# Paired attentions: first scores inside the last projection group, output tiles staged ahead, the key reload, two tap rounds and the table copy at other places

## The diff under test

In both paired attentions the first pair is scored inside the last projection group (three of four query blocks before its third tile, one before its fourth), and VectorE and ScalarE work on that pair ahead of the group's eviction. The tables of the first two pairs go to two free stage slots, since the eviction uses t. The dil projections run in the order q, v, k instead of q, k, v. The buffers of the low parts move, so that all four tiles of the first output group are staged into two stage slots and split before the attention ends; the second output group's tiles follow. The reload of the memory keys and values stands behind the first output group instead of ahead of it. The first two rounds of diagonals stand ahead of and behind values(1, 0) instead of behind values(1, 1). The copy that spreads the distance table in DRAM (skew) stands behind the pw2 groups instead of behind glu(1).

```diff
@@ schedule
         for g in range(2):
+            if after == "fox" and g:
+                do("keys_back", {})
             do("group", group_counts("add", tiles), "add", src, g, rhs, None, fresh and g == 0, tiles,
                at=g, bias=bias, row0=row0, after=after if g == 0 else None, since=since,
+               behind=after if g else None,
...
-    do("skew", {})
+    do("tables_out", {})
...
+    do("diag_hi_first", {})
     values(1, 0, UNIT_B, free=((part_lo, 0),))
+    do("diag_lo_first", {})
     taps(7)
     values(1, 1, UNIT_C, free=((psum_read, -1),))
-    do("diag_hi_first", {})
-    do("diag_lo_first", {})
...
     add("pw2", "mid", gain=gain("norm_mem_g"), bias="conv_pw2_b", since=KV["part_lo"])
+    do("skew", {})
...
-    groups("proj", "fox_wq", "h", "q", g=1, scale=HEAD_DIM ** -0.5, ahead=WO_AHEAD)
+    groups("proj", "fox_wq", "h", "q", g=1, scale=HEAD_DIM ** -0.5, ahead=WO_AHEAD, early="fox")
     do("attend", attention_counts("fox"), "fox")
-    do("keys_back", {})
     add("fox_wo", "q", gain=gain("norm_mem_g", 1), fresh=False, after="fox")
...
-    normed("proj", "dil_q", "h", "q", n=2, scale=HEAD_DIM ** -0.5)
+    normed("proj", "dil_q", "h", "q", scale=HEAD_DIM ** -0.5)
+    groups("proj", "dil_q", "h", "q", g=1, scale=HEAD_DIM ** -0.5, columns=True)
+    groups("proj", "dil_v", "h", "v", n=2, rows=TB)
     groups("proj", "dil_k", "h", "k")
-    groups("proj", "dil_k", "h", "k", g=1, columns=True)
-    groups("proj", "dil_v", "h", "v", rows=TB)
-    groups("proj", "dil_v", "h", "v", g=1, rows=TB, ahead=WO_AHEAD)
+    groups("proj", "dil_k", "h", "k", g=1, ahead=WO_AHEAD, early="dil")
     do("attend", attention_counts("dil"), "dil")
@@ SyncE, group
-                stage_at = stage[:, slot]
-                if after in ("fox", "dil") and j == WO_AHEAD:
-                    sp.wait_ge(weighed, b.at("weighed"))
-                sp.wait_ge(tile_lo, b.at("tiles", j - SLOTS + 1))
+                stage_at = stage[:, wo_stage(b, j, after)]
+                if after in ("fox", "dil") and j >= WO_AHEAD:
+                    sp.wait_ge(tile_lo, b.at("tiles", j - WO_AHEAD + 1))
+                elif behind in ("fox", "dil") and j < WO_AHEAD:
+                    sp.wait_ge(tile_lo, b.at("tiles", j - SLOTS + WO_AHEAD + 1))
+                else:
+                    if behind in ("fox", "dil"):
+                        sp.wait_ge(weighed, b.at("weighed"))
+                    sp.wait_ge(tile_lo, b.at("tiles", j - SLOTS + 1))
@@ GpSimd, attend (behind the last pair)
+            for j in range(WO_AHEAD, 4):
+                tile(j, kind)
@@ TensorE, group (before tile j == 2)
+                    if early == "mem":
+                        attention = attention_steps(4 - base)
+                        attention[0](0)
+                    else:
+                        attention = pair_steps(early, 4 - base)
+                        for i in SCORED[0:3]:
+                            attention[0](0, i)
+                if early in ("fox", "dil") and j == 3:
+                    attention[0](0, SCORED[3])
@@ ScalarE, group
+            if early in ("fox", "dil"):
+                load_tables, exps, _turned, _out = pair_steps(early, 4 - 4 * b.parity)
+                if early == "dil":
+                    act.wait_ge(skewed, 16)
+                for p in range(2):
+                    act.wait_ge(tile_lo, b.at("tiles", 2 + p + 1))
+                    load_tables(p)
...
+            if early in ("fox", "dil"):
+                for eo, i in EXPD:
+                    exps(0, eo, i)
@@ ScalarE, attend
-            for p in range(PAIRS + 2):
+            for p in range(1, PAIRS + 2):
+                if p == PAIRS:
+                    split_tiles(WO_AHEAD, 4 - WO_AHEAD, kind)
                 exps(p, EVEN, 0)
@@ VectorE, group
+            if early in ("fox", "dil"):
+                shift, over_sum, _turned, _out = pair_steps(early, 4 - base)
+                dve.wait_ge(tiles_used, b.at("tiles", 2))
+                for eo, i in SHIFTED:
+                    shift(0, eo, i)
+                for eo, i in SUMMED:
+                    over_sum(0, eo, i)
```

More of the change, by code:

```diff
@@ L487, in build_in @@
     WID = 1280
-    prob = [at(f"prob{i}", [P, WID], F32, R_H + i * 5 * KB) for i in range(4)]
+    prob = [at(f"prob{i}", [P, WID], F32, R_H + start * KB) for i, start in enumerate((0, 17, 5, 22))]
     stat = at("stat", [P, 3, 4 * TB], F32, region(12 * TB * 4))
     ident_r, mask_r = at("ident_r", [P, 2, P], F32R, R_ACC), at("mask_r", [P, 2, P], F32R, R_ACC + 1024)
-    pt_hi = [at(f"pt_hi{i}", [P, WID], F32R, R_H + (20 + 5 * i) * KB) for i in range(2)]
-    pt_lo_at = [[at(f"pt_lo{i}_{s}", [P, WID], F32R, at_slot + s * 4 * KB) for i, at_slot in enumerate((R_ST, R_W + 16 * KB))]
-                for s in (0, 2)]
+    pt_hi = [at(f"pt_hi{i}", [P, WID], F32R, R_H + start * KB) for i, start in enumerate((10, 27))]
+    pt_lo_at = [[(at(f"pt_lo0_{s}", [P, S], F32R, R_ST + (4 * s + 6) * KB),
+                  at(f"pt_lo1_{s}", [P, WID - S], F32R, R_ST + (4 * s + 3) * KB)),
+                 (at(f"pt_lo2_{s}", [P, S], F32R, R_H + 15 * KB),
+                  at(f"pt_lo3_{s}", [P, WID - S], F32R, R_ST + 4 * s * KB))] for s in (0, 2)]
+    t_first_at = [at(f"t_first{s}", [P, 4, S], F32, R_ST + 4 * s * KB) for s in (0, 2)]
     kv_parts = [part[:, :, :].bitcast(F32).rearrange("p a n -> p (a n)") for part in (km_hi, km_lo, vm_hi, vm_lo)]
@@ L499, in build_in, with free_slots, wo_stage @@
     pt_lo_m = [at(f"pt_lo_m{i}", [P, MB * S], F32R, R_MID + (12 + 8 * i) * KB) for i in range(2)]
-    def pt_lo_of(b):
-        first_free = (b.count["tiles"] + WO_AHEAD) % SLOTS
-        return pt_lo_at[first_free // 2]
+    def free_slots(b):
+        return (b.count["tiles"] + WO_AHEAD) % SLOTS // 2
+    def wo_stage(b, j, after):
+        slot, _v = loaded_at(b, j)
+        return (slot + 2) % SLOTS if after in ("fox", "dil") and j >= WO_AHEAD else slot
     operand = {"h": (h_hi, h_lo), "mid": (mid_hi, mid_lo), "q": (q_hi, q_lo), "k": (k_hi, k_lo),
@@ L646, in _, with group @@
             src_of[f"down2{layer}"] = plain(A["ffn_w_down_2"][layer])
-        def group(kind, src, g, rhs, dst, fresh, tiles, row0=0, first_group=False, after=None, **_):
+        def group(kind, src, g, rhs, dst, fresh, tiles, row0=0, first_group=False, after=None, behind=None, **_):
             nonlocal stage_at
@@ L699, in group, with tile @@
         def group(kind, src, g, rhs, dst, fresh, tiles, after=None, **_):
-            for j in range(2 if after else 0, tiles):
+            for j in range(0 if after is None else 2 if after == "mem" else tiles, tiles):
                 tile(j)
-        def tile(j):
+        def tile(j, after=None):
             slot, _v = loaded_at(b, j)
             pool.wait_ge(tile_hi, b.at("tiles", j + 1))
-            pool.tensor_tensor(w_lo[:, slot], stage[:, slot], w_hi[:, slot].bitcast(F32),
+            pool.tensor_tensor(w_lo[:, slot], stage[:, wo_stage(b, j, after)], w_hi[:, slot].bitcast(F32),
                                ALU.subtract).then_inc(tile_lo, 1)
@@ L806, in group @@
                         pe.wait_ge(keys_back, 64)
-                    attention = attention_steps(4 - base)
-                    attention[0](0)
+                    if early == "fox":
+                        pe.wait_ge(consts, 3)
+                    if early == "mem":
[7 more added lines that the diff above has]
+                    attention[0](0, SCORED[3])
                 if after:
@@ L1066, in pair_steps @@
             offs, widths, _keys, pt = attention_shape(kind)
-            pt_lo = pt_lo_of(a)
+            pt_lo = pt_lo_at[free_slots(b)]
             def scores(p, i):
@@ L1119, in weigh @@
                 for j, (col, tok) in enumerate(pt):
-                    for lhs, mov in ((v_hi, pt_hi), (v_hi, pt_lo), (v_lo, pt_hi)):
+                    hi = pt_hi[eo][:, col:col + S - tok]
+                    lo = pt_lo[eo][1][:, col - S:col - tok] if j else pt_lo[eo][0][:, :]
+                    for lhs, mov in ((v_hi, hi), (v_hi, lo), (v_lo, hi)):
                         last = pe.matmul(ps[0:rows, ob + 3, tok:S], lhs[:, j, p * P:p * P + rows],
-                                         mov[eo][:, col:col + S - tok], start=n == 0, stop=n == 3 * TB - 1)
+                                         mov, start=n == 0, stop=n == 3 * TB - 1)
                         n += 1
@@ L1142, in attend @@
                 return
-            attention = pair_steps(kind, 4 * b.parity)
             scores, turn, weigh, _a, _pairs = attention
[L1145 to L1151, removed]
+            for p in range(1, PAIRS):
                 for i in SCORED[0:3]:
@@ L1198, in _, with split_tiles @@
         b = Book(act)
-        def split_tiles(first, n):
+        def split_tiles(first, n, after=None):
             for m in range(first, first + n):
@@ L1208, in split_tiles @@
                 act.wait_ge(tiles_used, b.at("tiles", m - SLOTS + 1))
```

(32 more changed lines are left out.)

## The computation

```python
def conformer_conv(h, w_pw1, ...):                # first layer, taps of width 31
    u = h @ w_pw1 + b_pw1
    a, gate = jnp.split(u, 2, axis=-1)
    u = a * jax.nn.sigmoid(gate)
    u = lax.conv_general_dilated(u, w_dw ...) + b_dw
    u = jax.nn.silu(layernorm(u, ln_g, ln_b))
    return u @ w_pw2 + b_pw2

def fox_attention(h, w_q, w_o, k, v, c_bhs):      # 16 heads of 64, causal, in blocks of 128 queries
    s = jnp.einsum("bqhd,bkhd->bhqk", qi, k) * scale
    s = s + (ci[..., :, None] - c_bhs[:, :, None, :])
    p = jax.nn.softmax(jnp.where(mask, s, -jnp.inf), axis=-1)
    return einsum("bhqk,bkhd->bqhd", p, v) @ w_o

def memory_cross_attention(h, mem_n, w_q, w_k, w_v, w_o):   # 4 heads of 256, 256 memory keys
    ...

def dilated_attention_mixer(h, w_qkv, w_out, rel_bias):
    # 16 heads of 64; three dilated branches merged by their log-sums, which is one softmax
    # over causal scores plus a table of bias and log-count per distance
    return o.reshape(bsz, seq, D_MODEL) @ w_out
```

## Where the time went without the edit

| | |
|---|---|
| median of 3 runs | 2717.88 us (2716.99 to 2720.0) |
| the profiled execution, its time | 2718.38 us |
| the profiled execution, its span | 2716.6 us |
| mean granted TensorE clock | 0.988 |
| TensorE matmul busy | 2638.9 us (97%) |
| VectorE busy | 1022.2 us (38%) |
| ScalarE busy | 940.3 us (35%) |
| GpSimd busy | 1252.3 us (46%) |
| share of the chain that ended last | PE 94%, VectorE 2%, GpSimd, DMA and ScalarE 1% each |
| chain, costliest line | L882, 83% |

### Its profile

How to read it: one execution, slowest core, us unless ns; L and a number is a source line. 1 busy time by engine, 2 the same in 40 slices (tenths; PEclk the granted TensorE clock), 3 DMA queues, 4 the chain that set the end, 5 groups by cost and what they waited for, 6 DMA issues and landing times.

```text
span 2716.6 us, 31653 instructions
## 1 busy us (share of the span) xinstructions
PE 2638.9 (97%) x12431; PEld 2186.3 (80%) x12431; DVE 1022.2 (38%) x1350; ACT 940.3 (35%) x1301; POOL 1252.3 (46%) x620
## 2 busy tenths in 40 slices
PE   8989999999999898999999999999999988999998
PEld 7877888888888786888888888888888867888887
DVE  6875444122144473441221563411114245421212
ACT  4344544222233473442222523322224246322223
POOL 3644534444444484344444444444444457444442
PEclk9999999999999999999999999999999999999999
DMA  4641312332232115123232323233332311333231
GB/s 161 201 171 62 101 55 89 105 97 97 98 98 86 60 35 178 55 88 107 96 98 95 99 93 99 88 102 98 96 101 89 101 52 62 107 96 101 94 101 55
DMA packets 171440, 262.44 MB, mean 97 GB/s; under 512 B 16419, under 2 KB 80347, under 8 KB 170283
## 3 DMA queue, kind: packets, MB, share of 16 engines
q1 hardware_dynamic: 161018, 236.34, 27.1%
q10 hardware_dynamic: 10288, 24.26, 2.6%
HBM read 254.17 MB, written 11.61 MB: 98 GB/s over the span
## 4 chain that ended last, share of the span: by engine, by line
PE 94%; DVE 2%; POOL 1%; DMA 1%; ACT 1%; issue 0%; SPq 0%; ACTq 0%; DVEq 0%
PE ps L882 83%; PE ps L1121 2%; PE ps L965 2%; PE ps L980 2%; PE ps L1106 1%; PE ps L1081 1%; PE ps L1056 1%; POOL w_lo L708 1%; POOL prob L754 1%; PE ps L1027 1%; DMA stage<-in_conv_pw_w 0%; PE ps L777 0%; DMA stage<-in_fox_wo 0%; DVE q_lo L1639 0%; ACT w_hi L1209 0%
## 5 line engine op out<-in xcount | busy, mean ns | idle before, releaser
L708 POOL TENSOR_TENSOR w_lo<-stage,w_hi 128x1024 fp32r<-128x1024 f32 x444 | 1077.4, 2435 | 1306.6 <-ACT w_hi L1209 1306.4
L1209 ACT ACTIVATE w_hi<-stage 128x1024 fp32r<-128x1024 f32 x444 | 463.7, 1056 | 1155.6 <-PE ps L882 1103.5
L882 PE MATMUL ps<-h_hi,w_hi 128*128 128x512 f32 x1912 | 751.2, 393 | 10.1 <-POOL w_lo L708 10.1
L882 PE MATMUL ps<-h_lo,w_hi 128*128 128x512 f32 x1912 | 746.5, 390 | 0.0
L882 PE MATMUL ps<-h_hi,w_lo 128*128 128x512 f32 x1912 | 746.2, 390 | 0.0
L882 PEld LDWEIGHTS ps<-h_hi,w_hi 128*128 128x128 f32 x1912 | 360.4, 189 | 88.1 <-issue 13.5
L882 PEld LDWEIGHTS ps<-h_lo,w_hi 128*128 128x128 f32 x1912 | 360.2, 188 | 76.8 <-issue 2.4
L882 PEld LDWEIGHTS ps<-h_hi,w_lo 128*128 128x128 f32 x1912 | 360.3, 188 | 75.2
L882 PE MATMUL ps<-mid_hi,w_hi 128*128 128x512 f32 x992 | 386.0, 389 | 1.4 <-POOL w_lo L708 1.4
L882 PE MATMUL ps<-mid_lo,w_hi 128*128 128x512 f32 x992 | 385.9, 389 | 0.0
L882 PE MATMUL ps<-mid_hi,w_lo 128*128 128x512 f32 x992 | 385.9, 389 | 0.0
(11 more groups left out here) (238 smaller groups left out, 2683.4 us busy)
## 6 DMA issues: line engine op xcount, KB each, us to landing
stage<-in_ff_w SPq DMA_DIRECT2D x256, 256.0 KB, 2.9
stage<-in_ffn_w_gate SPq DMA_DIRECT2D x88, 256.0 KB, 2.8
stage<-in_ffn_w_up SPq DMA_DIRECT2D x88, 256.0 KB, 3.0
stage<-in_ffn_w_down SPq DMA_DIRECT2D x88, 256.0 KB, 2.9
stage<-in_conv_pw_w SPq DMA_DIRECT2D x48, 256.0 KB, 3.5
stage<-in_conv_w_in SPq DMA_DIRECT2D x48, 256.0 KB, 2.9
stage<-in_attn_w_qkv SPq DMA_DIRECT2D x48, 256.0 KB, 3.0
stage<-in_mem_wk SPq DMA_DIRECT2D x32, 256.0 KB, 3.0
```

Source lines behind the costliest of these rows:

```text
L708: pool.tensor_tensor(w_lo[:, slot], stage[:, slot], w_hi[:, slot].bitcast(F32), ALU.subtract).then_inc(tile_lo, 1)
L882: last = pe.matmul(ps[:, banks[n], 0:width], lhs, mov, start=k == 0 and m == 0, stop=k == 2 * tiles - 1 and m == 2)
L1209: act.activation(w_hi[:, slot], stage[:, slot], ACT.Copy).then_inc(tile_hi, 1)
```

## Measured

Faster: a run takes 1.8% less time than it did.

The changed kernel takes 2669.41 us (median of 4 runs, 2668.47 to 2670.74) against 2718.94 us for the kernel before (4 runs): 49.5 us less, a ratio of 0.9818 with a 95% interval of 0.9801 to 0.9835.

A forecast was written before the change was run, and what follows sets the result against it. TensorE was taken to bound the kernel nearly everywhere, so only its standstills could be won back: 30.8 + 18 + 7 = 55.8 us, giving 2662 us, with a range of 2648 to 2684 us.

The forecast's parts named there:

- the late output tiles: End of fox and dil: third output tile requested only at the last weighing; fox's 12.2 us stall and dil's should vanish.
- the smaller low-part stalls: Remaining waits for low weight parts, beside the table copy: should go with it, so all 30.8 us are taken.
- the stall ahead of the fourth pw1 group: Ahead of the 8.18 us tile: GpSimd awaits tap parts before splitting it; earlier diagonals should remove this, within the 30.8 us.
- the table copy delays tiles at its old place: Remaining low-part stalls stand beside the copy; moved, it lands beside tiles with several groups' slack, charged nothing.
- the lower clock behind the five stalls: After stalls the clock is lower, a tile taking 8.18 us instead of 5.47 us; 7 us estimated for five places.
- the early first pair: Both attention starts: table transfer and first normalisation go under the last group's final two tiles, winning 18 of 19.2 us.

## Afterwards

### Why the prediction was nearly right, and which term was too large

The main cause of the 49.5 us is that TensorE no longer stands still at four weight tiles, and waits less than half as long at two attention starts: those waits fell from 50.0 us (30.8, 14.1 and 5.1 us) to 8.8 us (1.4, 5.7 and 1.7 us). That is 41.2 of the 47.7 us between the two profiled spans. TensorE's busy time fell by another 4.8 us for the same 12431 matmuls, with a granted clock of 0.993 on average where it was 0.988. Put back one at a time, the early pair, the early tiles, the diagonals and the table copy cost 11.7, 18.1, 9.1 and 7.6 us, 46.5 us together; the reload of the memory keys and the order of the dil projections were not put back alone. The forecast was 2662 us, 55.8 us less; the measured time lies 7.4 us above it.

*That the late output tiles cost fox 12.2 us and dil a like stall, and that staging them early removes both:* right. With only those tiles loaded late again both stalls were back, 7.2 us each, and the kernel took 18.1 us more. Of fox's 12.2 us, 5 us came, by the traces, from the reload of the memory keys beside it (the tile landed in 8.11 us beside it and in 3.14 us without it). Staging and later reload have to be read together there.

*That the smaller low-part stalls stand beside the table copy and go with it, so that all 30.8 us are won:* right but for 1.4 us. The one of 2.4 us went. The one of 1.4 us stands ahead of the first pw2 tiles (280.70 us before), while the tiles beside the copy land by 95 us, and it is in all eight profiles.

*That GpSimd, waiting in order for the tap parts, made the stall ahead of the fourth pw1 group:* right. With the first diagonals (the tap matrices that GpSimd helps to build) alone at their old place the 7.7 us stall was back and the kernel took 9.1 us more.

*That the table copy delays tiles at its old place and nothing at the new one:* right in kind. Put back to its old place, it cost 5.3 us in the stretch of the pw1 groups. At the new place the copy adds no wait: TensorE waits 2.1 us in the first memory attention, as it did before. Yet that attention, from the first pw2 tiles to the feed-forward stage, takes 178.7 or 178.8 us in all six profiles with the copy at the new place, and 177.7 us in the two with the copy at the old one. In the second memory attention, which the change leaves alone, two of the eight profiles are 1.0 us longer as well, so whether the copy costs that 1 us or chance does is open.

*That the lower clock behind the five stalls is worth 7 us:* right at those places, too much for the whole span. Between the two profiles the tile behind the diagonals went from 8.18 to 5.45 us, the pw1 group ahead of it from 23.64 to 21.80 us, and the 216 matmuls behind each attention from 50.61 and 51.10 us to 49.04 us: 8.2 us together. Elsewhere some of it was lost again: fox's first ten transposes took 1.31 us before and 2.37 us after. Over the whole span TensorE's busy time fell by 4.8 us.

*That the early first pair takes 18 of the 19.2 us of waits at the two attention starts:* this is the term that was too large. It took the table's transfer and the pair's own work as all that stood on the chain, and put the last group's eviction, 4.7 us on VectorE, at nothing. In the changed kernel 7.4 us of waits remain: 19.2 less 7.4 is 11.8 us, where 18 were forecast. With the first pair alone put back behind the group, these waits were 15.1 us and the kernel took 11.7 us more. The missing 6.2 us are most of the 7.4 us by which the forecast missed. What remains is visible in the timeline of the changed kernel around 920 us, VectorE's and TensorE's rows (start us, us, instruction, idle before it):

```profile
920.11 2.36 DVE L1676 TENSOR_TENSOR q_lo<-t,q_hi 128x1024 fp32r<-128x1024 f32 x2
...
922.57 2.37 PE L1135 MATMUL ps<-ident,prob 128*128 128x128 f32 x10 [2.52 <-issue]
```

Pair 0 was scored and normalised early, but the transposes write the banks that the last group's eviction still reads, and wait for its low parts too. They start at 922.57 us, 0.1 us after that eviction's last instruction (920.11 + 2.36). Leaving out most of the eviction's low part shortened the eviction by only 1.1 us, as ScalarE's high part then set its end; both sets of transposes came 1.1 us sooner behind the eviction's start at each attention, and the kernel took 1.2 us less, in runs that overlap. The second set starts 4.0 us after the eviction's end in either kernel, since pair 1's scores are shifted on VectorE, and its first exponentials taken on ScalarE, in between. An early first pair shortens this start; it does not reduce it to one engine's work.

### What to carry to other kernels

Work that is pulled ahead of a boundary gains only up to the next thing that the boundary still holds: ask which banks, buffers and in-order engines the second step needs, not only the first. Before crediting a stall to one wait, look at what else starts at that moment; here a reload issued at the same moment made, by the traces, 5 of 12.2 us. And in a kernel that one engine bounds, the list of that engine's waits, with the slower instructions behind each, is nearly the whole sum.

### What was not expected of the hardware

A short wait is at times followed by a lower clock and at times not, in one and the same program. The changed kernel was profiled in two executions. Ahead of dil's first transposes TensorE waits 3.18 us in both. Here is that set from TensorE's timeline of the first execution (start us, us, instruction, idle before it):

```profile
2180.12 1.28 PE L1135 MATMUL ps<-ident,prob 128*128 128x128 f32 x10 [3.18 <-issue]
```

And in the second execution:

```profile
2179.52 2.37 PE L1135 MATMUL ps<-ident,prob 128*128 128x128 f32 x10 [3.18 <-issue]
```

The ten transposes take 1.28 us in one and 2.37 us in the other. In fox the wait ahead of the first set is 2.52 and 2.53 us, and the first set takes 2.37 us in both; there the lower clock lasts longer in one. These are both sets in the first execution:

```profile
922.57 2.37 PE L1135 MATMUL ps<-ident,prob 128*128 128x128 f32 x10 [2.52 <-issue]
...
926.46 2.37 PE L1135 MATMUL ps<-ident,prob 128*128 128x128 f32 x10 [0.16 <-DVE pt_lo L1676]
```

And in the second:

```profile
923.09 2.37 PE L1135 MATMUL ps<-ident,prob 128*128 128x128 f32 x10 [2.53 <-issue]
...
926.98 1.38 PE L1135 MATMUL ps<-ident,prob 128*128 128x128 f32 x10 [0.27 <-DVE pt_lo L1676]
```

From 917 to 935 us the granted clock averages 0.81 in the first and 0.91 in the second, between the level of 2.4 GHz and that of 1.2 GHz. From the feed-forward stage to the end of fox's last weighing the first took 561.4 us and the second 560.3 us. Behind the 2.1 us wait in the first memory attention the clock averaged 0.91 over the 18 us from 362 us in the changed kernel and 1.00 over the same work before, with the table copy at another place. The Trainium skill, TensorE: Matmul & The Clock Gate, section "What's actually happening", says that "the default state is throttled, and activity releases the throttle", and that the slow part at a kernel's start varies from run to run. Here it varies in mid-kernel too: the two executions have 1.28 and 2.37 us for the same ten transposes. A difference of 1 us between two profiles of this kernel need not be the program's.
